# Upper and lower halves of the forgetting logarithms in one stationary side of the running sums

**Profiler page.** The page is one execution under the profiler, slowest core; times in us unless marked ns, Lnnn a source line. Parts: engine busy times, 40 slices in busy tenths (PEclk is TensorE's granted clock), DMA queues, the critical chain, the costliest instruction groups (busy, mean ns, idle before and its releaser), DMA issues.

```text
span 219.7 us, 4403 instructions; the slowest of 8 cores (218.6 to 219.7 us)
## 1 busy us (share of the span) xinstructions
PE 211.1 (96%) x1388; PEld 142.6 (65%) x1388; DVE 89.7 (41%) x177; ACT 78.8 (36%) x166; POOL 20.6 (9%) x53
## 2 busy tenths in 40 slices
PE   6899999999999999999999999999999999999990
PEld 2599887865677788786499777775333334466660
DVE  0489773953964876357355363411101001010101
ACT  4488853072556575223363142221030010400002
POOL 6640006003010000010000201000000000000000
PEclk9999999999999999999999999999999999999996
DMA  4999999999999888957999999999999999999701
GB/s 96 247 316 322 316 345 287 321 352 323 345 322 316 234 265 256 300 199 213 316 302 336 333 307 335 337 339 339 293 293 351 314 335 339 358 309 287 250 0 48
DMA packets 19797, 63.16 MB, mean 287 GB/s; under 512 B 2368, under 2 KB 3392, under 8 KB 19776
## 3 DMA queue, kind: packets, MB, share of 16 engines
q1 hardware_dynamic: 19520, 62.23, 88.4%
q0 software_dynamic: 176, 0.52, 0.9%
q10 hardware_dynamic: 80, 0.13, 0.2%
HBM read 62.62 MB, written 0.26 MB: 286 GB/s over the span
## 4 chain that ended last, share of the span: by engine, by line
PE 92%; DMA 3%; ACT 1%; issue 1%; DVE 1%; SPq 1%; ACTq 0%; DVEq 0%
PE bank L1276 37%; PE bank L1268 14%; PE bank L1270 13%; PE bank L1269 13%; PE bank L1283 5%; DMA x_raw<-in_xt 3%; PE bank L1510 2%; PE bank L1474 2%; PE bank L1487 1%; PE bank L1571 1%; PE bank L1450 1%; PE bank L1290 0%; PE bank L1555 0%; PE bank L1386 0%; ACT mv L812 0%
## 5 line engine op out<-in xcount | busy, mean ns | idle before, releaser
L966 DVE SCALAR_TENSOR_TENSOR w_halves<-w_raw,gains,w_halves 128x256 fp32r<-128x256 f32 (+2 forms) x34 | 19.3, 584 | 12.9 <-ACT w_halves L748 12.8
L1268 PE MATMUL bank<-w_halves,xt 128*128 128x296 f32 (+1 forms) x64 | 22.8, 356 | 1.1 <-DVE w_halves L966 1.1
L748 ACT ACTIVATE w_halves<-w_raw,gains 128x256 fp32r<-128x256 f32 (+2 forms) x34 | 19.3, 582 | 12.2 <-PE bank L1270 8.8
L1269 PE MATMUL bank<-w_halves,xt 128*128 128x296 f32 (+1 forms) x64 | 22.1, 345 | 0.0
L1270 PE MATMUL bank<-w_halves,xt 128*128 128x296 f32 (+1 forms) x64 | 22.0, 344 | 0.0
L654 POOL TENSOR_TENSOR stat<-stat,neg_half 128x1 f32<-128x1 f32 (+3 forms) x8 | 6.2, 778 | 112.6 <-DVE stat L1237 37.6
L1276 PE MATMUL bank<-w_raw,h_t 128*64 128x512 f32 (+2 forms) x76 | 16.4, 540 | 0.0
L1097 DVE SCALAR_TENSOR_TENSOR hidden<-bank,stat,silu 128x512 f32<-128x512 f32 (+1 forms) x3 | 2.1, 707 | 32.6 <-PE bank L1276 32.6
L1268 PEld LDWEIGHTS bank<-w_halves,xt 128*128 128x128 f32 x64 | 12.2, 190 | 3.0 <-issue 1.8
L1268 PE MATMUL bank<-xt,w_halves 128*128 128x512 f32 x32 | 13.4, 418 | 0.0
L1269 PEld LDWEIGHTS bank<-w_halves,xt 128*128 128x128 f32 x64 | 12.2, 191 | 1.3
(11 more groups left out here) (274 smaller groups left out, 408.6 us busy)
## 6 DMA issues: line engine op xcount, KB each, us to landing
w_raw<-in_w SPq DMA_DIRECT2D x40, 512.0 KB, 12.8
late_x<-in_w SPq DMA_DIRECT2D x20, 512.0 KB, 9.8
w_raw<-in_w SPq DMA_DIRECT2D x13, 384.0 KB, 12.4
late_km<-in_w SPq DMA_DIRECT2D x6, 512.0 KB, 13.4
late_vm<-in_w SPq DMA_DIRECT2D x6, 512.0 KB, 13.0
late_halves<-in_w SPq DMA_DIRECT2D x6, 512.0 KB, 14.8
late_mem<-in_w SPq DMA_DIRECT2D x5, 512.0 KB, 10.0
x_raw<-in_xt SPq DMA_DIRECT2D x8, 256.0 KB, 7.4
```

Of the source, the lines that this page charges most:

```text
L748: act.activation(halves(n)[0], raw(n), ACT.Copy, scale=gains[:, g:g + 1]).then_inc(w_hi, 1)
L966: dve.scalar_tensor_tensor(lo, raw(n), gains[:, g:g + 1], hi.bitcast(F32), ALU.mult, ALU.subtract).then_inc(w_lo, 1)
L1268: pe.matmul(dst, lhs[0], rhs[0], start=first, stop=False, skip_group_check=True)
L1269: pe.matmul(dst, lhs[0], rhs[1], start=False, stop=False, skip_group_check=True)
```

**Timings so far.**

| | kernel before |
|---|---|
| timed runs | 221.38 us and 242.31 us (median 231.84 us) |
| profiled execution | 221.28 us, span of its slowest core 219.7 us |
| spans of the eight cores | 218.6 to 219.7 us |
| granted TensorE clock, mean of each core | 0.991 to 0.996 |
| TensorE busy | 211.1 us, 96% of the span, 1388 matmuls |
| VectorE, ScalarE, GpSimd busy | 89.7, 78.8, 20.6 us |
| DMA | 63.16 MB, mean 287 GB/s |
| chain that ended last | TensorE 92%, DMA 3%, all else 5% |

**Task.**

```python
log_f = jax.nn.log_sigmoid((f_logit + f_bias).astype(jnp.float32))     # [1, 512, 8]

def _forgetting_attention(q, k, v, log_f):
    cum = jnp.cumsum(log_f, axis=1)                                    # running sums over the tokens
    ...
    s = jnp.einsum('bqhd,bkhd->bhqk', qb, k).astype(jnp.float32) * scale
    s = s + (cum_q.transpose(0, 2, 1)[:, :, :, None] - cum_k[:, :, None, :])
    s = jnp.where(_causal_mask(i, seq), s, -jnp.inf)
    p = jax.nn.softmax(s, axis=-1)
    return jnp.einsum('bhqk,bkhd->bqhd', p, v)
```

**Patch.** The lower half of the logarithms moves into columns 17 to 24 of the same 32-column stationary side whose columns 1 to 8 hold the upper half. The running sums take one matmul per block of tokens, four instead of eight, with 32 stationary columns instead of 64, and leave the sums of the upper halves in PSUM rows 1 to 8 and those of the lower halves in rows 17 to 24. `SUM_ROWS` goes from 9 to 32, so `k_side` and `q_side` are read over 128 rows instead of 105, and the selecting ones in `q_side` name both rows of each head: sixteen linked `affine_select` calls on GpSimd instead of eight. The tile `logf_r` is 128 elements a partition instead of 512.

```diff
--- before.py
+++ after.py
@@ -37,7 +37,7 @@
 MLA, FOX = 0, 1
 
 
-CUM_Q, CUM_LO, CUM_Q_LO, SUM_ROWS = 32, 64, 96, 1 + NH
+LOW_SUMS, CUM_Q, CUM_LO, CUM_Q_LO, SUM_ROWS = 16, 32, 64, 96, 32
 SIDE_ROWS = CUM_Q_LO + SUM_ROWS
 
 ROT_ROWS = 3 * ROPE + 1
@@ -447,7 +447,7 @@
         hidden = sb("hidden", [P, 2, HALF], F32, z)
         out_rows = sb("out_rows", [P, HALF], F32, z)
         z = zone(4 * kb)
-        logf_r = sb("logf_r", [P, 2, NT, 2, 32], F32R, z)
+        logf_r = sb("logf_r", [P, NT, SUM_ROWS], F32R, z)
         krf = sb("krf", [P, NT, RF], F32, z + 2 * kb)
         kr_rot = sb("kr_rot", [P, NT, ROPE], F32, z + 2 * kb + 640)
         probs_t = sb("probs_t", [P, 2, NT, P], F32, z)
@@ -662,7 +662,7 @@
                                pattern=[[-1, P]], channel_multiplier=1).then_inc(consts_made, 1)
             pool.wait_ge(consts_made, 1)
 
-            pool.memset(logf_r[:, :, :, :, :].bitcast(F32), 0.0)
+            pool.memset(logf_r[:, :, :].bitcast(F32), 0.0)
             pool.memset(k_side[:, :].bitcast(F32), 0.0)
             link(pool.memset(q_side[:, :, :, :].bitcast(F32), 0.0))
             link(pool.memset(same_row[:, :], 0.0))
@@ -679,8 +679,10 @@
                 heads = q_side[r * OWN:r * OWN + SUM_ROWS, :, :, :]
                 for b in range(2):
                     for j in range(2):
-                        link(pool.affine_select(out=heads[:, b, j, :], in_=heads[:, b, j, :].bitcast(F32), compare_op=ALU.not_equal, fill=1.0,
-                                                base=-1 - 2 * b - j, pattern=[[-4, SIDES], [0, OWN]], channel_multiplier=1))
+                        for first in (0, LOW_SUMS):
+                            link(pool.affine_select(out=heads[:, b, j, :], in_=heads[:, b, j, :].bitcast(F32),
+                                                    compare_op=ALU.not_equal, fill=1.0, base=-1 - first - 2 * b - j,
+                                                    pattern=[[-4, SIDES], [0, OWN]], channel_multiplier=1))
             pool.memset(q_side[0:1, :, :, :].bitcast(F32), 1.0)
             made = pool.memset(qr_t[3 * ROPE:ROT_ROWS, :, :, :].bitcast(F32), 1.0)
             made.then_inc(sides_made, 1)
@@ -863,8 +865,7 @@
                 elif kind == "forget halves":
                     act.wait_ge(forget_log, 1)
                     act.wait_ge(sides_made, 1)
-                    act.activation(logf_r[:, 0, :, :, 1:NH + 1], f_log[:, :, :].unsqueeze(2).to_broadcast([P, NT, 2, NH]),
-                                   ACT.Copy).then_inc(logf_hi, 1)
+                    act.activation(logf_r[:, :, 1:NH + 1], f_log[:, :, :], ACT.Copy).then_inc(logf_hi, 1)
                 elif kind == "cum":
                     src = full(step)
                     act.wait_ge(sides_made, 1)
@@ -1154,8 +1155,8 @@
                                              ALU.subtract).then_inc(forget_log, 1)
                 elif kind == "forget halves":
                     dve.wait_ge(logf_hi, 1)
-                    dve.tensor_tensor(logf_r[:, 1, :, :, 1:NH + 1], f_log[:, :, :].unsqueeze(2).to_broadcast([P, NT, 2, NH]),
-                                      logf_r[:, 0, :, :, 1:NH + 1].bitcast(F32), ALU.subtract).then_inc(logf_lo, 1)
+                    dve.tensor_tensor(logf_r[:, :, LOW_SUMS + 1:LOW_SUMS + NH + 1], f_log[:, :, :], logf_r[:, :, 1:NH + 1].bitcast(F32),
+                                      ALU.subtract).then_inc(logf_lo, 1)
                 elif kind == "cum":
                     src = full(step)
                     dve.wait_ge(*taken(step, "ACT"))
@@ -1446,9 +1447,8 @@
                     pe.wait_ge(masks_made, NT)
                     pe.wait_ge(logf_lo, 1)
                     for t in range(NT):
-                        for s in range(2):
-                            mm = pe.matmul(dst[0:OWN, :], logf_r[:, s, t, :, :].rearrange("p j n -> p (j n)"), upto[:, t, :],
-                                           start=t + s == 0, stop=t + s == NT, skip_group_check=True)
+                        mm = pe.matmul(dst[0:SUM_ROWS, :], logf_r[:, t, :], upto[:, t, :], start=t == 0, stop=t == NT - 1,
+                                       skip_group_check=True)
                     mm.then_inc(full(step), 1)
                 elif kind == "S":
                     _, fam, b = step
```

**After the run.** New time over old: 0.9956, so close to no change.

| | before | after |
|---|---|---|
| executions of the comparison, those near 242 us left out | 221.17 to 222.37 us | 220.34 to 220.72 us |
| ratio of the two, 95% interval | | 0.9956, 0.9940 to 0.9972 |
| profiled execution, span of its slowest core | 221.28 us, 219.7 us | 220.96 us, 219.4 us |
| mean span of the eight profiled cores | 219.1 us | 218.5 us |
| TensorE busy, matmuls | 211.1 us, 1388 | 209.0 us, 1384 |

By the ratio the kernel is 0.97 us faster (0.44% of 221.5 us), with an interval of 0.6 to 1.3 us. Executions of either kernel in which some cores run at a granted clock near 0.87 take about 242 us and are left out, which is why the plain medians (221.61 and 241.55 us) say nothing about the change.

A forecast was written before the change was run, and what follows sets the result against it. The prediction took TensorE, busy 96% of the span, to bound the kernel. Its terms: 221.3 - 0.92 (four matmuls removed) + 0.1 (VectorE slowed beside GpSimd) = 220.5 us, range 218.9 to 222.5 us.

The forecast's parts named there:

- The products are on the path, at 0.23 us each: Running sums on TensorE's chain: eight matmuls take 1.84 us, four remain at 0.92 us, so 0.92 us goes.
- The narrower side and the 128 rows cost and bring nothing: Running sums, their splits and side matmul: 32 columns for 64 and 128 rows for 105 change no time.
- The weight stream gives nothing back: Weight loads after the sums: TensorE asks 0.9 us earlier; slots coming free throttle transfers, so most of it stays.
- GpSimd's set-up ends 3.8 us later, with 29 us to spare: Eight added selections, 0.48 us each: set-up ends about 18.4 instead of 14.5 us; ScalarE's copy first waits at 47.80 us.
- VectorE beside GpSimd costs 0.1 us: Set-up stretch: VectorE, slowed beside GpSimd while it feeds TensorE, adds 0.1 us.
- The strongest way to no gain: Selections delay TensorE's first products by one operation pair or more; weight stream absorbs the 0.92 us: 222.3 us.

The follow-up runs named there:

- another pairing: Changed kernel of the first comparison against the changed kernel without selections for the lower rows, timed in another series: core span 0.17 us above (0.06 to 0.29).

**Why the prediction was right, and which terms were off.**

The main cause of the gain is that four of eight matmuls, each 0.23 us, left an engine that has hardly a gap from there to the end. From the first product of the running sums to the end the profiled cores took 167.4 us before and 166.5 us after, 0.9 us less in the mean of eight. About 0.2 us of it is lost again before the sums, where the eight added selections on GpSimd slow VectorE. That leaves some 0.7 us: in a second comparison the two kernels differed by 0.65 us (0.51 to 0.81) in the mean span of their cores (those at a granted clock above 0.98; core span below). The ratio of whole executions, 0.9956 (0.9940 to 0.9972), gives 0.97 us, with an interval of 0.6 to 1.3 us that holds these values. The prediction was 220.5 us, 0.8 us below the kernel before; the executions took 220.34 to 220.72 us. Its range, 218.9 to 222.5 us, would have held no change at all, so it is the terms that the runs below test.

- **The products are on the path, at 0.23 us each.** Right. Their piece of the chain of waits went from 1.84 to 0.94 us. Leaving out four of the products in the old kernel, with nothing else changed, took 1.00 us (0.88 to 1.12) off its mean core span.
- **The narrower side and the 128 rows cost and bring nothing.** Right. Products of 32 and of 64 stationary columns both follow each other every 0.23 us; the side matmul takes 446 ns over 128 rows as over 105, and the splits of the sums 588 and 682 ns over 32 rows as over 9.
- **The weight stream gives nothing back.** The prediction expected that most of the gain would stay, since loads wait for free slots and not TensorE for loads. All of it stayed, although the DMA engines are busy 98% or more from 120 to 200 us: with four products left out 1.00 us came off, and with each of the four made five times the mean core span grew by 3.67 us for sixteen products, 0.23 us apiece.
- **GpSimd's set-up ends 3.8 us later, with 29 us to spare.** The slack was right and the size off: on the slowest core it ended at 18.85 instead of 14.52 us, 4.3 us later (4.5 us in the mean over the cores). The forecast took 0.48 us a selection from two starts with nothing in the way; the next selection in the same lines already took 0.74 us. A selection that starts while VectorE runs a `tensor_tensor` waits for its end, and the distance is then up to 1.00 us. Nothing waited for the set-up.
- **VectorE beside GpSimd costs 0.1 us.** The mechanism was right and the term too small: 0.2 us. It had no row behind it. Between 8 and 24 us some five or six of 11 `tensor_tensor` a core take 0.77 us for 0.69, one or none without the added selections, VectorE's lead over TensorE shrinks, and where it is used up TensorE starts a group of twelve products up to 0.16 us late, and its second product another 0.07 us. Eighty matmuls from about 13.8 to 26 us take 12.62 us with the added selections and 12.40 us in the changed kernel without them. The spans agree within their intervals: the changed kernel without the added selections saved 0.97 us and with them 0.65 us (two series, 0.32 us apart, 0.11 to 0.50; 0.17 us in another pairing), and sixteen extra selections in the kernel before cost 0.13 us (0.03 to 0.24). The cost doesn't grow with their number: with sixteen more on top of the change the 80 matmuls take 12.64 us and the span changes by -0.02 us (-0.15 to 0.12), since the last of VectorE's pieces is taken at about 20 us, whatever GpSimd does after it.

The Trainium skill, "SBUF — State Buffer", section "Who interferes with whom", says that a VectorE instruction with two SBUF inputs contends with a GpSimd instruction that reads SBUF, and not with one that only writes it. The trace agrees: both inputs of the `tensor_tensor` lie in SBUF, it took 0.77 us in most cases when it started beside a running `affine_select`, and 0.68 us beside the memsets that end the set-up.

The strongest way to no gain was a delay of TensorE's first products with the stream absorbing the rest. Of the delay 0.2 us came about; of the absorbing nothing did.

**What to carry to other kernels.**

On an engine that runs without gaps to the end, a removed matmul is worth its distance to the next one (0.23 us for 512 moving columns here, at 32 and at 64 stationary columns): stack narrow stationary sides that share a moving side, and pay for it with rows that nobody streams. Set-up work on an idle engine was not free here while VectorE fed the path (0.2 us); place it after that stretch if nothing waits for it. Small stalls of TensorE need not show as idle time: compare the distances between the starts of its matmuls. A difference under 1 us is read from means over cores and executions and from the stretch after the uneven first loads, not from one core's span.

**What the runs showed of the hardware.**

- `tensor_tensor`, 128x512 float32, both inputs in SBUF: 0.68 to 0.69 us alone, mostly 0.77 to 0.78 us when GpSimd's `affine_select` is running as it starts.
- The other way round GpSimd waits: a selection of 0.28 us that starts during a `tensor_tensor` ends 0.15 us after it and so takes up to 0.83 us (56 cases in the profile after).
- A group of products starts at the earliest 0.14 us after VectorE's last write for it. Stalls of up to 0.16 us at such a place are not shown as idle time, since the durations of matmuls overlap.
- Weight loads of 32, 64 and 128 columns take 108, 134 and 190 ns, but the products of 512 columns keep 0.23 us in any case.
- The time from the start of a core to its first running sum varies by 1.1 to 1.6 us among the eight cores of one execution, more than the whole change.
